# Scan decay arguments: running sums through DRAM instead of repeated by TensorE

### Which function is being tuned?

```python
def segsum(a):
    cs = jnp.cumsum(a, axis=-1)
    diff = cs[..., :, None] - cs[..., None, :]
    mask = jnp.tril(jnp.ones((t, t), dtype=bool))
    return jnp.where(mask, diff, -jnp.inf)
...
# mamba2_mixer
dt = jax.nn.softplus((dt_raw + dt_bias).astype(jnp.float32))
a = -jnp.exp(a_log.astype(jnp.float32))
y = ssd_chunked_scan(xh * dt[..., None].astype(xh.dtype), dt * a, bm, cm)
# y_t = sum_{s<=t} C_t.B_s exp(sum_{s<k<=t} da_k) x_s
y = (y + xh * d_skip[:, None]).reshape(b, l, D_INNER)
yg = (y * jax.nn.silu(z)).astype(jnp.float32).reshape(b, l, SSM_GROUPS, D_INNER // SSM_GROUPS)
yg = yg * lax.rsqrt(jnp.mean(jnp.square(yg), axis=-1, keepdims=True) + RMS_EPS)
```

### Which lines change?

The sums are no longer spread by TensorE. ScalarE copies the 32 rows of running sums to SBUF, GpSimd's queue writes them to DRAM, and SyncE's queue reads each pair's two rows back repeated over the 128 partitions, into the buffer of the decays itself: pairs 0 and 1 in one transfer, then one transfer for pair 2, then two for each unit load. `decay_arg` now reads and writes SBUF, the second block first and the first block in place, with a wait between. VectorE does `skip(hp)` before `decay_arg(hp + 2)`. The split of the sums into high and low parts, the doubled rows and the `pick` columns go.

```diff
+        cs_dram = nc.dram_tensor("running_sums", (32, T), F32)
...
-        csT = mem("sums_parts", 128, [P, T], F32R)
-        da_twice = mem("da_twice", 129, [P, 128])[:, :]
-        pick = mem("pick", 202, [P, 32], F32R)
+        cs_rows = mem("sums_rows", 128, [32, T])
...
-        dec = [mem(f"decay{b}", (96, 99, 130)[b], [P, 2, 384]) for b in range(3)]
+        dec_first = mem("decay_first", 96, [P, 4, 384])[:, :, :]
+        dec = [dec_first[:, 0:2, :], dec_first[:, 2:4, :], mem("decay2", 130, [P, 2, 384])[:, :, :]]
...
# SyncE
+            def sums_in(hp):
+
+                sp.wait_ge(S["d_read"], 1 + hp - 1)
+                if hp > 2:
+                    sp.wait_ge(S["y_done"], hp - 2)
+                sp.dma_start(dec[hp % 3][:, :, 0:T], bass.AP(cs_dram, 2 * hp * T, [[0, P], [T, 2], [1, T]])
+                             ).then_inc(S[f"decay_in{hp % 2}"], 16)
+
             for u in LOADS:
 
                 name, n = ORDER[u]
+                done = u - RING - at("in", 16)
+                if done == 0:
+                    sp.wait_ge(S["early_dma"], 16)
+                    sp.dma_start(dec_first[:, :, 0:T], bass.AP(cs_dram, 0, [[0, P], [T, 4], [1, T]])
+                                 ).then_inc(S["decay_in1"], 16)
+                if done == 1:
+                    sums_in(2)
+                if 2 <= done <= 8:
+                    for hp in range(2 * done - 1, min(2 * done + 1, PAIRS)):
+                        sums_in(hp)
...
# ScalarE
-            A(small_hi[:, :], small_raw[:, :], ACT.Copy).then_inc(S["small_act"], 1)
-            A(pick[0:32, :], const[0:32, 0:32], ACT.Copy)
-            A(pick[32:64, :], const[32:64, 32:64], ACT.Copy).then_inc(S["small_act"], 1)
+            A(small_hi[:, :], small_raw[:, :], ACT.Copy).then_inc(S["small_act"], 2)
...
-            A(csT[0:64, :], PS[0:64, 6, 0:T], ACT.Copy).then_inc(S["small_act"], 1)
+            A(cs_rows[:, :], PS[0:32, 6, 0:T], ACT.Copy).then_inc(S["small_act"], 1)
...
# TensorE
-            twice = da_twice.rearrange("p (t n) -> p t n", t=TT)
-            mm(PS[0:64, 6, 0:T], twice[:, 0, :], triu_ones, start=True, stop=False)
-            mm(PS[0:64, 6, P:T], twice[:, 1, :], triu, start=False, stop=True).then_inc(S["small_mm"], 1)
+            mm(PS[0:32, 6, 0:T], da[:, 0, :], triu_ones, start=True, stop=False)
+            mm(PS[0:32, 6, P:T], da[:, 1, :], triu, start=False, stop=True).then_inc(S["small_mm"], 1)
...
-            def running(hp):
-
-                wait(pe, S["d_read"], hp - 1)
-                for c in range(2):
-                    o, one = PS[:, 2 + hp % 2, c * T:(c + 1) * T], pick[:, 2 * hp + c:2 * hp + c + 1].to_broadcast([P, P])
-                    last = mm(o, one, csT[:, :], start=True, stop=True)
-                last.then_inc(S["csb_done"], 1)
-
...
-                pe.wait_ge(*((S["z_done"], 7 + i) if i < 2 else (S["d_read"], PAIRS - 3 + i)))
+                if i < 2:
+                    pe.wait_ge(S["z_done"], 7 + i)
...
-            pe.wait_ge(S["scan_init"], 3)
-            running(0)
-            running(1)
             z_half(1, 1)
             for hp in range(PAIRS):
                 if hp % 2 == 1 and hp < PAIRS - 1:
                     scores((hp + 1) // 2)
-                if hp < PAIRS - 2:
-                    running(hp + 2)
...
# VectorE
-                    for c in range(2):
-                        last = dve.tensor_copy(da_twice.rearrange("p (t o n) -> p t o n", t=TT, o=2)[:, :, c, :],
-                                               da_all.rearrange("p (t n) -> p t n", t=TT))
...
-            dve.wait_ge(S["small_act"], 2 + 1)
-            tt(csT[32:64, :], PS[32:64, 6, 0:T], csT[32:64, :].bitcast(F32), ALU.subtract).then_inc(S["small_read"], 1)
+            ts(ncs, PS[:, 5, 0:64], -1.0, None, ALU.mult).then_inc(S["small_read"], 2)
+            dve.wait_ge(S["silu_done"], 16)
...
             def decay_arg(hp):
-                dve.wait_ge(S["csb_done"], hp + 1)
-                wait(dve, S["y_done"], hp - 2)
+                dve.wait_ge(*((S["decay_in1"], 16) if hp < 2 else (S[f"decay_in{hp % 2}"], 16 * ((hp + 1) // 2))))
                 for c in range(2):
-                    n, o = 2 * hp + c, PS[:, 2 + hp % 2, c * T:(c + 1) * T]
-                    stt(dec[hp % 3][:, c, 0:T], o, ncs[:, n:n + 1], mask_neg, ALU.add, ALU.add)
-                    last = stt(dec[hp % 3][:, c, T:T + P], o[:, P:T], ncs[:, 32 + n:33 + n], mask_neg[:, 0:P],
-                               ALU.add, ALU.add)
+                    n, d = 2 * hp + c, dec[hp % 3][:, c, :]
+                    last = stt(d[:, T:T + P], d[:, P:T], ncs[:, 32 + n:33 + n], mask_neg[:, 0:P], ALU.add, ALU.add)
+                step(last)
+                for c in range(2):
+                    n, d = 2 * hp + c, dec[hp % 3][:, c, 0:T]
+                    last = stt(d, d, ncs[:, n:n + 1], mask_neg, ALU.add, ALU.add)
                 last.then_inc(S["d_read"], 1)
...
             for hp in range(PAIRS):
+                skip(hp)
                 if hp < PAIRS - 2:
                     decay_arg(hp + 2)
-                skip(hp)
...
# GpSimd
-            pool.memset(csT[64:P, :].bitcast(F32), 0.0).then_inc(S["scan_init"], 1)
-            pool.memset(pick[64:P, :].bitcast(F32), 0.0).then_inc(S["scan_init"], 1)
...
+            pool.wait_ge(S["small_act"], 2 + 1)
+            pool.dma_start(cs_dram[:, :], cs_rows[:, :]).then_inc(S["early_dma"], 16)
             for hp in range(PAIRS):
                 pool.wait_ge(S["exp_done"], hp + 1)
```

More of the change, by code:

```diff
@@ L577, in _ @@
                     step(A(rr["a_log"], rr["a_log"], ACT.Exp))
-                    softplus(64, ("dt_read", 1, "dt_exp"))
+                    softplus(64, ("d_read", 1, "dt_exp"))
             def z_read(n):
@@ L613, in decay @@
                     A(cbs[g % 2][:, :], PS[:, 0, 0:384], ACT.Copy).then_inc(S["cb_read"], 1)
-                act.wait_ge(S["d_read"], hp + 1)
+                act.wait_ge(S["d_read"], 1 + hp + 1)
                 A(dec[hp % 3][:, :, :], dec[hp % 3][:, :, :], ACT.Exp).then_inc(S["exp_done"], 1)
-            act.wait_ge(S["scan_init"], 4)
+            act.wait_ge(S["scan_init"], 2)
             act.preload_act_table_set("natural_log_exp_and_others")
@@ L819, in _ @@
             mod_read(1, 3, 3)
-            act.wait_ge(S["scan_init"], 5)
+            act.wait_ge(S["scan_init"], 3)
             plain_splits("mlp1", 1, 31)
@@ L2158, in _ @@
                     softplus(dt_all, 64, S["dt_exp"])
-                    step(stt(da_all.rearrange("p (t n) -> p t n", t=TT), dt_all.rearrange("p (t n) -> p t n", t=TT),
-                             -1.0, rr["a_log"].rearrange("p (o n) -> p o n", o=1).to_broadcast([P, TT, 32]), ALU.mult,
-                             ALU.mult))
-                    for c in range(2):
-                        last = dve.tensor_copy(da_twice.rearrange("p (t o n) -> p t o n", t=TT, o=2)[:, :, c, :],
-                                               da_all.rearrange("p (t n) -> p t n", t=TT))
-                    last.then_inc(S["da_done"], 1)
+                    stt(da_all.rearrange("p (t n) -> p t n", t=TT), dt_all.rearrange("p (t n) -> p t n", t=TT),
+                        -1.0, rr["a_log"].rearrange("p (o n) -> p o n", o=1).to_broadcast([P, TT, 32]), ALU.mult,
+                        ALU.mult).then_inc(S["da_done"], 1)
                 if n < 15:
@@ L2172, in _ @@
                        rr["dt_bias"].rearrange("p (o n) -> p o n", o=1).to_broadcast([P, TT, 32]), ALU.add
-                       ).then_inc(S["dt_read"], 1)
+                       ).then_inc(S["d_read"], 1)
             dve.wait_ge(S["small_mm"], 1 + 1)
-            ts(ncs, PS[:, 5, 0:64], -1.0, None, ALU.mult).then_inc(S["small_read"], 1)
-            dve.wait_ge(S["small_act"], 2 + 1)
-            tt(csT[32:64, :], PS[32:64, 6, 0:T], csT[32:64, :].bitcast(F32), ALU.subtract).then_inc(S["small_read"], 1)
+            ts(ncs, PS[:, 5, 0:64], -1.0, None, ALU.mult).then_inc(S["small_read"], 2)
+            dve.wait_ge(S["silu_done"], 16)
             for n in range(8):
@@ L2257, in ln_part @@
                 if r == 0:
-                    dve.wait_ge(S["early_dma"], 16)
+                    dve.wait_ge(S["early_dma"], 32)
                 s = slice(512 * c, 512 * c + 512)
@@ L2324, in mlp @@
                 if m == 0:
-                    dve.wait_ge(S["early_dma"], 32)
+                    dve.wait_ge(S["early_dma"], 48)
                 for e in range(3, CHUNKS):
@@ L2932, in _ @@
             pool.wait_ge(S["scan_init"], 1)
-            pool.memset(csT[64:P, :].bitcast(F32), 0.0).then_inc(S["scan_init"], 1)
-            pool.memset(pick[64:P, :].bitcast(F32), 0.0).then_inc(S["scan_init"], 1)
-            pool.wait_ge(S["scan_init"], 3)
             pool.memset(yrs, RMS_EPS).then_inc(S["scan_init"], 1)
```

### Where does the old version spend its time?

The page is one execution under the profiler, slowest core; times in us unless marked ns, Lnnn a source line. Parts: engine busy times, 40 slices in busy tenths (PEclk is TensorE's granted clock), DMA queues, the critical chain, the costliest instruction groups (busy, mean ns, idle before and its releaser), DMA issues.

```text
span 1226.4 us, 18285 instructions
## 1 busy us (share of the span) xinstructions
PE 1203.3 (98%) x7564; PEld 973.3 (79%) x7564; DVE 832.1 (68%) x1114; ACT 597.4 (49%) x798; POOL 110.7 (9%) x102
## 2 busy tenths in 40 slices
PE   9999999999999999999999999999999999999997
PEld 8999987899999789889999978987987864444442
DVE  5989777777888885787786575686747653444334
ACT  6665896254444375745444446584733422323122
POOL 0000753010000000000000000000710000000000
PEclk9999999999999999999999999999999999999999
DMA  9543334487877654246776535442124789999994
GB/s 372 180 172 138 118 124 152 192 320 270 310 303 276 238 195 149 103 157 260 275 304 210 203 138 212 169 153 103 69 103 165 291 319 406 422 421 420 421 421 197
DMA packets 42311, 289.73 MB, mean 236 GB/s; under 512 B 4685, under 2 KB 5093, under 8 KB 8432
## 3 DMA queue, kind: packets, MB, share of 16 engines
q1 hardware_dynamic: 36400, 252.76, 53.6%
q0 software_dynamic: 5824, 35.74, 7.7%
HBM read 286.38 MB, written 2.11 MB: 235 GB/s over the span
## 4 chain that ended last, share of the span: by engine, by line
PE 81%; DVE 12%; ACT 4%; issue 1%; DMA 1%; SPq 0%; POOL 0%; DVEq 0%; ACTq 0%
PE banks L1111 18%; PE banks L1112 17%; PE banks L1113 17%; PE banks L1909 9%; PE banks L1949 5%; DVE w_lo L2094 4%; DVE conv L2152 4%; PE banks L1722 2%; PE banks L1961 1%; DMA raw<-weights 1%; PE banks L1871 1%; ACT w_hi L498 1%; PE banks L1186 1%; PE banks L1320 1%; PE banks L1970 1%
## 5 line engine op out<-in xcount | busy, mean ns | idle before, releaser
L2094 DVE TENSOR_TENSOR w_lo<-raw,w_hi 128x2048 fp32r<-128x2048 f32 x142 | 326.2, 2303 | 78.0 <-ACT w_hi L498 77.9
L1111 PE MATMUL banks<-hT_hi,w_hi 128*128 128x256 f32 x1104 | 313.6, 284 | 0.0
L1113 PE MATMUL banks<-hT_hi,w_lo 128*128 128x256 f32 x1104 | 312.3, 283 | 0.0
L1112 PE MATMUL banks<-hT_lo,w_hi 128*128 128x256 f32 x1104 | 312.3, 283 | 0.0
L498 ACT ACTIVATE w_hi<-raw 128x2048 fp32r<-128x2048 f32 x142 | 270.3, 1908 | 15.9 <-DMA raw<-weights 15.9
L1111 PEld LDWEIGHTS banks<-hT_hi,w_hi 128*128 128x128 f32 x1104 | 211.5, 192 | 2.4 <-issue 1.2
L1112 PEld LDWEIGHTS banks<-hT_lo,w_hi 128*128 128x128 f32 x1104 | 211.6, 192 | 1.1
L1113 PEld LDWEIGHTS banks<-hT_hi,w_lo 128*128 128x128 f32 x1104 | 211.6, 192 | 0.0
L1909 PE MATMUL banks<-raw_m,half_group_T 128*64 128x512 f32 (+1 forms) x512 | 109.7, 579 | 0.1
L1111 PE MATMUL banks<-w_hi,act_hi 128*128 128x512 f32 x256 | 100.2, 391 | 0.4 <-DVE act_lo L2315 0.4
L1112 PE MATMUL banks<-w_lo,act_hi 128*128 128x512 f32 x256 | 99.9, 390 | 0.0
(11 more groups left out here) (482 smaller groups left out, 1866.4 us busy)
## 6 DMA issues: line engine op xcount, KB each, us to landing
raw<-weights SPq DMA_DIRECT2D x142, 1024.0 KB, 4.8
raw_m<-weights SPq DMA_DIRECT2D x94, 1024.0 KB, 14.2
mod_raw<-weights POOLq DMA_DIRECT2D x24, 1024.0 KB, 5.2
ln_gain_bias<-ln_rows POOLq DMA_DIRECT2D x4, 1024.0 KB, 6.0
raw<-weights SPq DMA_DIRECT2D x4, 512.0 KB, 7.1
h<-x SPq DMA_DIRECT2D x2, 512.0 KB, 4.8
h<-x POOLq DMA_DIRECT2D x1, 1024.0 KB, 5.5
rms_gain<-rms_rows POOLq DMA_DIRECT2D x2, 512.0 KB, 6.0
```

The lines of the kernel that those rows point to most:

```text
L1111: mm(out, a[0], b[0], start=start, stop=False)
L1112: mm(out, a[0], b[1], start=False, stop=False)
L1113: return mm(out, a[1], b[0], start=False, stop=stop)
L2094: tt(lo[u % RING][:, :], raw[u % RING][:, :], hi[u % RING][:, :].bitcast(F32), ALU.subtract).then_inc(S["w_lo_done"], 1)
```

### What were the times without the change?

| | |
|---|---|
| median of 3 runs | 1232.16 us (1228.58 to 1232.76) |
| the profiled execution's own time | 1228.2 us |
| its span in the profile | 1226.4 us |
| granted TensorE clock over the span | 0.998 of full speed |
| PE busy | 1203.3 us (98%) |
| DVE busy | 832.1 us (68%) |
| ACT busy | 597.4 us (49%) |
| POOL busy | 110.7 us (9%) |
| chain that ended last | PE 81%, DVE 12%, ACT 4%, issue 1%, DMA 1% |
| `raw<-weights`, 1024 KB by SyncE's queue, issue to landing | 4.8 us (median of 142) |
| `h<-x`, 1024 KB by GpSimd's queue, issue to landing | 5.5 us |

### What was predicted before the run?

TensorE was taken to bound the scan: 3.8 us for the spreading products and 0.5 us at the start, together 4.3 us, less 0.4 us for the shorter lead, gave a gain of 3.9 us: 1228.3 us, range 1226.0 to 1232.5 us.

### Faster or slower?

The edit hardly moved the run time (+0.28%).

The kernel after takes 1235.45 us (median of 20 runs, 1231.77 to 1236.99), the one before 1230.99 us in as many runs beside it (1228.49 to 1233.85). The ratio is 1.0028 with a 95% interval of 1.0021 to 1.0035, so about 3.4 us slower; the two medians alone lie 4.5 us apart. A gain of 3.9 us was forecast, with a range that ended at 1232.5 us.

A forecast was written before the change was run, and what follows sets the result against it.

The forecast's parts named there:

- TensorE bounds the scan, and what leaves its queue leaves the time: In the scan, TensorE is busy all the time, so removing its 32 spreading products was to save 3.8 us.
- the start: Ahead of the scan, TensorE's and VectorE's waits and the low part of the sums go: 0.5 us gained.
- The argument of a pair takes 1.7 us, and the way from one head to the head after next 5.1 us: Between heads: skip 0.5 us, argument 1.7, exponential 0.9, GpSimd's product 2, 5.1 in all, where two heads are 8 to 9 apart.
- The shorter lead costs 0.4 us: In the scan, the argument of pair hp+2 follows the skip of pair hp; 0.4 us lost, at pairs 12 and 15.
- I expect no wait for the transfers: In the scan, 256 KB transfers have nearly a head of about 4 us to land, 1 MB takes 4.8: no wait.
- The strongest way to the other side: Late arguments or transfers hold up ScalarE's fixed order: TensorE loses 8 us, time about 1236 us; slower given 0.12.

### Why was the prediction wrong?

The main cause: the change gave VectorE's argument instructions two tensors in SBUF (the sums and the mask), and such an instruction stands still while GpSimd executes one of its own. They kept VectorE busy for 45.0 us instead of 22.0. That pushed the exponential and GpSimd's product behind the moment at which TensorE wants the head. With nothing changed but the mask moved to PSUM, they took 23.6 us, TensorE waited 1.1 us instead of 6.8, and the kernel took 1227.67 us, 0.9966 (0.9952 to 0.9979) of before, instead of 1.0028.

- **"TensorE bounds the scan, and what leaves its queue leaves the time"**: held. The 32 spreading products, which the change takes off TensorE, stood on the chain at 0.12 us each. The forecast gain for them and for the start was 4.3 us. The first head of the changed kernel began 1.35 us earlier and the second 1.6 us (130.31 for 131.90 us). The kernel with the mask in PSUM, which has all of the rest of the change, won 4.2 us (3.7 us at the end of the scan in its trace, in which TensorE still waited 1.1 us).

- **"The argument of a pair takes 1.7 us, and the way from one head to the head after next 5.1 us"**: this is the step that failed. The 1.7 us was taken over from the kernel before, where the sums lay in PSUM. After, an argument (four instructions) took 2.8 us on average (45.0 / 16), up to 3.7 us (from 145.44 to 149.11 us). VectorE, which had 13.3 of 20 us of work in the stretch from 140 us, came to 19.9. It fell behind its own queue: at 187.2 us it took up the skip of pair 12, whose head had begun at 184.1. The chain then ran: skip, argument until 190.5, exponential until 191.4, GpSimd's product until 194.3, head 14 at 194.4. From the end of head 12 (184.9 us) to that product's end it took 9.4 us instead of the forecast 5.1. I had asked what the instruction costs, but not what it has to wait for in its new place.

- **"The shorter lead costs 0.4 us"** (the argument now follows the skip): the order alone made TensorE wait no longer, and a cost of 0.4 us is too small for the runs to confirm or exclude. With only the skip put ahead of the argument in the kernel before, the ratio was 1.0003 (0.9991 to 1.0015). In the changed kernel the new order even helps: with the old one put back the kernel took 1238.51 us (four runs), 1.0062 (1.0041 to 1.0082) of before.

- **"I expect no wait for the transfers"**: nearly right on the waits, wrong on the duration. The 256 KB took 4.3 us from issue to landing (median), hardly less than a 1 MB unit (4.8 us), and more than the head of about 4 us that I gave them. VectorE waited 0.8 us for them in all. With the transfers of pairs 3 to 15 left out the kernel took 1235.2 us, the same as with them. They matter more once the arguments are fast: with the mask in PSUM VectorE waited 3.8 us for them, and TensorE still only the 1.1 us.

- **The strongest way to the other side** named late arguments and transfers that hold up ScalarE's fixed order, 8 us of loss. It is half right, and the time it gave, about 1236 us, is near the measured one. The arguments did come late, and ScalarE waited 13.5 us for them where before it waited 2.1 (with the mask in PSUM 5.0). But the transfers had no part in it, ScalarE's own load was not the limit (busy 65.4 us of the 80 before, 64.5 after), and what made the arguments late, their own stretching, was not foreseen.

The sum of the traces closes within 0.1 us: from the second head to the last the changed kernel should have won about another 2.9 us (12 more pairs at 0.24 us), and it lost 4.2 + 1.6 = 5.8 us. That is 8.7 us to explain: 6.8 us are TensorE's waits, for GpSimd's products (3.8) and ahead of the group sums for VectorE's norm (3.0), and 1.8 us the clock, which was 0.91 over the 20 us from 140 us (20 x 0.09). With the later transfers left out the clock stayed at 1.00 there, and TensorE waited 1.4 us more instead (8.2 us).

The Trainium skill, page "SBUF — State Buffer", section "SBUF: two separate sides", says that VectorE and GpSimd share a pair of ports as "an exclusive lock, not a bandwidth split", and that a VectorE instruction with two SBUF inputs wants it, against a GpSimd instruction that reads SBUF; whoever starts first holds it for the whole instruction. The traces agree in all three points: the narrow arguments at 187.65 us end at 189.54 us, 0.15 us behind the end of GpSimd's gate, as 11 other pairs do within 0.01 us; GpSimd's product that starts inside a split takes 2.9 us instead of 1.84; and with the mask in PSUM no argument is stretched (343 ns median, 349 at most).

Only seen, not tested by itself: the dip of the clock. As the scan ended as late without it, it isn't needed for the loss. A kernel without a GpSimd product, which would show the other side of the lock, was not tried.

### What carries over to other kernels?

Before an operand moves from PSUM to SBUF, count the SBUF tensors of each VectorE instruction that reads it: with two of them, it stood still here while GpSimd worked in SBUF, and durations taken from its PSUM form no longer hold. A constant operand (a mask, here 1 KB a partition) in a free PSUM bank ended that; here this alone turned a loss of 0.28% into a gain of 0.34%. In a profile the sign is the spread of one instruction's duration (345/809/1550 ns), with ends that fall just behind the ends of GpSimd's instructions.

### What did the runs show of the hardware that was not expected?

- A duration in the profile can hold a wait that no idle column shows: about 21 us of VectorE's "busy" time in the scan was standing still (45.0 us, against 23.6 with the mask in PSUM), so that VectorE looked like the bottleneck at 19.86 of 20 us.

- A short idle time of TensorE can be followed by a slow stretch. After, TensorE had nothing to do from about 153.9 to 155.75 us, waiting for VectorE to be through with the norm of the group before; then the granted clock was at its lower level, 1.2 GHz instead of 2.4, for most of 156 to 160 us:

```profile
154.00:155.00 1.00, 0.00 (x0) 0.00 (x0) 1.00 (x3) 0.72 (x2) 0.00 (x0) 1.00 1.00 420
...
156.00:157.00 1.00, 1.00 (x4) 0.86 (x4) 1.00 (x1) 1.00 (x2) 1.00 (x1) 0.63 0.75 191
157.00:158.00 1.00, 1.00 (x4) 0.73 (x3) 1.00 (x2) 1.00 (x1) 1.00 (x2) 0.50 0.29 91
158.00:159.00 1.00, 1.00 (x6) 1.00 (x5) 0.96 (x3) 0.49 (x2) 0.33 (x1) 0.50 0.00 0
```

(stretch, its length, PE, PEld, DVE, ACT, POOL, clock, DMA share, GB/s)

  It isn't a rule: with the later transfers left out TensorE was idle for the same 1.8 us, up to 155.8 us, and the clock stayed at 1.00. What decides between the two was not tested.

- A transfer of 256 KB (two rows of 1 KB, read again for each of 128 partitions) took 4.3 us from issue to landing, a unit of 1 MB in the same kernels 4.8 us.
